# Hybrid streaming encoder trunk on eight cores: ScalarE's root table ahead of y's squares, one chunk fewer rounded ahead of the fourth seam, three residues moved on VectorE

## The chip, the cores and the metric

One Trainium2 chip, all 8 cores, one program on every core. The metric is device time in microseconds (us) of the slowest core, as the median of the runs shown.

## What is computed

Two layers; in each a half-step SwiGLU block, a mixer, and a second half-step SwiGLU block, each between RMSNorms:

```
h = h + 0.5 * rms(swiglu(rms(h)))         # ffn, 2816 wide
h = h + rms(w_out @ sum_b sigmoid(gate_b) * P_b(branch_b))   # mixer: pool, attention, conv branches
h = h + 0.5 * rms(swiglu(rms(h)))         # ffn
```

The model width is 1024. There are 512 prompt frames and 8 x 16 sample frames; each core has 128 rows (x_main). For the first ffn and the first mixer it also has 64 rows of history (the "halo", held in `hh`). All arithmetic is fp32.

## The kernel before

**Phases and chunks.** The program runs six phases, ffn, mix, ffn, ffn, mix, ffn (numbered p = 0 to 5). All weights come as one stream of 186 chunks of 1 MB: 33 for an ffn, 27 for a mixer. In this text a chunk is named by its place in its phase: mixer chunk 0 is the first of a mixer, chunks 19 to 22 are the branch projections (C_BRANCH, two for each half of the output), 23 to 26 the output projection (C_OUT). The end of a phase is called a seam: y, the phase's output in PSUM, is squared, its mean's root is inverted, y is scaled and added to h, and h is turned and becomes the x of the next phase. The fourth seam (p = 3) lies between the first ffn of layer 2 and its mixer; the second and the fifth (p = 1, 4) end a mixer.

**What one chunk costs each engine.** A weight is split into two rounded parts. SyncE's queue loads a chunk into one of 11 `raw` buffers, in order, and waits only for the buffer to come free (L246 to L251). ScalarE rounds the chunk into one of 4 `w_hi` buffers (`his`, L767 to L777, the cast on L776). VectorE subtracts, and `w_lo` stands where `raw` was (`los`, L1028 to L1036, the subtraction on L1034). TensorE then runs the chunk: a pass of w_hi over the rounded x (x_hi) and over its rest (x_lo), L386, which waits for `hi_made`; and after it a pass of w_lo over x_hi, L392, which waits for `lo_made` (L389). Both semaphores count chunks. A halo pass (L401) follows where there is halo. When its last matmul is done, the chunk counts as used (`chunk_used`), and its raw buffer and, four chunks on, its w_hi buffer come free.

**What sets the order.** Each engine runs its own instruction list in order, written out by hand. `his(n)` and `los(n)` go on rounding up to, not including, chunk n, so where such a call stands and with which n decides what ScalarE and VectorE do ahead of the next wait. A call whose chunks are done already does nothing. AHEAD = 4.

- ScalarE's `y_stat` (L819 to L837) ends a phase: `his` up to two chunks into the next phase, the square of y's first half when all chunks but the last are used (L827), a dummy root that loads the root table (L829), the square of the second half when the last chunk is used (L831), the root (L835).
- VectorE's `add_y` (L1076 to L1095): `los` into the next phase, by SEAM_LO two chunks after an ffn and one after a mixer; then y times its gain (L1089, each half after its square), the reciprocal (L1092), and the addition to h in four pieces (L1095).
- TensorE spends a seam on ten matmuls that keep it busy (`keep_warm`, L410), and then turns h (L436).
- The next phase opens on ScalarE with x_hi (L797), a `his` up to chunk 2 of the phase, and h's own square and root (`x_stat`, L804); on VectorE with x_lo (L1053), `los` up to chunk 2, and the reciprocal of that root (`x_inverse`, L1070, semaphore `inv_made`). In a mixer ScalarE then waits for `inv_made` (L910) ahead of its next `his`.
- `add_yh` (L1097 to L1106) is the halo's seam, once, on VectorE at the start of the first mixer: sum, gain, a wait for ScalarE's root, reciprocal, and hh. TensorE turns hh (L445) between mixer chunks 2 and 3, and after chunk 3 come the halo passes.
- The merge is the end of a mixer. On VectorE `branch(0)` gates and sums the first half of the branch outputs (its last step is L1293), `branch(1)` the second half. After each, TensorE turns the sum (L741), ScalarE rounds it (L1009), and VectorE makes its rest (`merged_low`, L1298). TensorE's order is: chunks 19, 20, 21, turn of half 0, chunk 22, chunk 23, turn of half 1, chunks 24, 25, 26.

Of the kernel before, what the change touches and what calls it, by code (L numbers as in the profile page):

```python
# [24 lines left out]
ACT = mybir.ActivationFunctionType  # L25
# [31 lines left out]
C_KVP, C_CX, C_Q, C_BG, C_GATE = 0, 2, 4, 6, 7  # L57
NGATE = 3 * D // BANK
C_BRANCH = C_GATE + 2 * NGATE
C_OUT = C_BRANCH + 4  # L60
MIX_CHUNKS = [(KQ, BANK)] * 6 + [(KD, CW)] + [(KQ, BANK)] * (2 * NGATE + 4 + 4)
PHASES = ["ffn", "mix", "ffn"] * DEPTH
CHUNK_SHAPES = [s for ph in PHASES for s in (FFN_CHUNKS if ph == "ffn" else MIX_CHUNKS)]
PHASE0 = [sum(len(FFN_CHUNKS if q == "ffn" else MIX_CHUNKS) for q in PHASES[:i]) for i in range(len(PHASES) + 1)]
# [6 lines left out]


AHEAD, MID_LO = 4, 3
SEAM_LO = {"ffn": 2, "mix": 1}

WARM, FIRST_WARM = 10, (6, 6)

# [16 lines left out]
def trunk_kernel(nc, x_main, x_halo, weights, g_post, b_gate, sinks, params, w_pool, k_ext, v_ext, s_pool, s_conv,  # L94
                 cache_rows, ident_in, mask_in, band_main, band_halo, band_state, shift_main, shift_halo, shift_state,
                 o_y, o_kvp, o_e, o_cache):
    with ExitStack() as ctx:
# [3 lines left out]
        def sb(name, cols, dt=F32, over=None, skip=0):  # L101

            if over is None:
                at, cursor[0] = cursor[0], cursor[0] + (4 * cols + 31) // 32 * 32
            else:
                at = place[over] + 4 * skip
            place[name] = at
            return nc.alloc_sbuf_tensor_at(name, [P, cols], dt, offset=at)
# [16 lines left out]
        eps1, eps4 = sb("eps1", 1), sb("eps4", 1)  # L125
# [89 lines left out]
        def st(i, n=P):  # L215
            return stat[0:n, i:i + 1]

        X_MS, X_RT, X_IV, Y_MS, Y_MS1, Y_RT, Y_IV = (i * len(PHASES) for i in range(7))
        XH_MS, XH_RT, XH_IV, YH, SPARE = 50, 52, 54, 56, 60
# [19 lines left out]
        with nc.Block() as block:  # L239
# [524 lines left out]
            def _(act):  # L764
                split = [0]

                def his(upto):  # L767

                    while split[0] < min(upto, NCHUNK):
                        c = split[0]  # L770
                        n = CHUNK_SHAPES[c][0] * CHUNK_SHAPES[c][1]
                        act.wait_ge(loaded[c % NR], 16 * (c // NR + 1))

                        if c >= NHI:
                            act.wait_ge(chunk_used, c - NHI + 1)
                        act.copy(w_hi[c % NHI][:, 0:n], raw[c % NR][:, 0:n]).then_inc(hi_made, 1)  # L776
                        split[0] += 1  # L777
# [41 lines left out]
                def y_stat(p):  # L819

                    ffn = PHASES[p] == "ffn"
                    c_end = PHASE0[p + 1]
                    b, scale = (0, 2 * D ** -0.5) if ffn else (4, D ** -0.5)
                    his(c_end - 2 + AHEAD)

                    act.wait_ge(chunk_used, c_end - 1)
                    act.activation(square[:, 0:BANK], ps[:, b, :], ACT.Square, scale=scale, accum_out=st(Y_MS + p)).then_inc(y0_square, 1)  # L827

                    act.activation(st(SPARE), eps1[:, :], ACT.Sqrt)  # L829
                    act.wait_ge(chunk_used, c_end)  # L830
                    act.activation(square[:, BANK:], ps[:, b + 1, :], ACT.Square, scale=scale, accum_out=st(Y_MS1 + p)).then_inc(y1_square, 1)  # L831
                    act.wait_ge(y1_square, p + 1)

                    act.wait_ge(y0_eps, p + 1)
                    act.activation(st(Y_RT + p), st(Y_MS1 + p), ACT.Sqrt, bias=st(Y_MS + p)).then_inc(y_root, 1)  # L835
                    if p == 0:
                        act.copy(low_y[0:H, :], ps[H:P, 4:6, :].rearrange("p b n -> p (b n)")).then_inc(y_low, 1)  # L837
# [178 lines left out]
                for l in range(DEPTH):  # L1016
                    ffn(2 * l, 3 * l)
                    y_stat(3 * l)
                    mixer(l, 3 * l + 1)
                    y_stat(3 * l + 1)  # L1020
                    ffn(2 * l + 1, 3 * l + 2)
                    y_stat(3 * l + 2)

            @block.vector
            def _(dve):
                split = [0]

                def los(upto):  # L1028

                    while split[0] < min(upto, NCHUNK):  # L1030
                        c = split[0]
                        n = CHUNK_SHAPES[c][0] * CHUNK_SHAPES[c][1]
                        dve.wait_ge(hi_made, c + 1)
                        dve.tensor_tensor(w_lo[c % NR][:, 0:n], raw[c % NR][:, 0:n], w_hi[c % NHI][:, 0:n].bitcast(F32),  # L1034
                                          ALU.subtract).then_inc(lo_made, 1)
                        split[0] += 1  # L1036
# [3 lines left out]
                def own(ins):  # L1040

                    ins.then_inc(dve_step, 1)
                    steps[0] += 1
                    dve.wait_ge(dve_step, steps[0])
# [31 lines left out]
                def add_y(p):  # L1076

                    c_end = PHASE0[p + 1]
                    ffn = PHASES[p] == "ffn"
                    b = 0 if ffn else 4  # L1080
                    los(c_end + SEAM_LO[PHASES[p]])
                    dve.wait_ge(g_spread, 2 * (p + 1))
                    for half in range(2):
                        cols = slice(half * BANK, (half + 1) * BANK)

                        dve.wait_ge((y0_square, y1_square)[half], p + 1)
                        if half == 0:
                            dve.tensor_tensor(st(Y_MS + p), st(Y_MS + p), (eps4 if ffn else eps1)[:, :], ALU.add).then_inc(y0_eps, 1)
                        y = dve.tensor_tensor(y_gain[:, cols], ps[:, b + half, :], g_row[:, cols], ALU.mult)  # L1089
                    own(y)  # L1090
                    dve.wait_ge(y_root, p + 1)
                    own(dve.reciprocal(st(Y_IV + p), st(Y_RT + p)))  # L1092
                    for pair in range(PAIRS):
                        cols = slice(2 * pair * P, 2 * (pair + 1) * P)
                        dve.scalar_tensor_tensor(h[:, cols], y_gain[:, cols], st(Y_IV + p), h[:, cols], ALU.mult, ALU.add).then_inc(h_ready, 1)  # L1095

                def add_yh():  # L1097

                    dve.wait_ge(y_low, 1)
                    y = ps[0:H, 4:6, :].rearrange("p b n -> p (b n)")  # L1100
                    dve.tensor_tensor(y_h[0:H, :], y, low_y[0:H, :], ALU.add).then_inc(y_sum, 1)
                    dve.wait_ge(y_sum, 1)
                    own(dve.tensor_tensor(low_y[0:H, :], y_h[0:H, :], g_row[0:H, :], ALU.mult))
                    dve.wait_ge(yh_root, 1)
                    own(dve.reciprocal(st(YH + 2, H), st(YH + 1, H)))
                    dve.scalar_tensor_tensor(hh[0:H, :], low_y[0:H, :], st(YH + 2, H), hh[0:H, :], ALU.mult, ALU.add).then_inc(hh_ready, 1)  # L1106
# [60 lines left out]
                def mixer(m, p):  # L1167
                    c0, s, halo = PHASE0[p], p, m == 0
# [62 lines left out]
                    def split_mix(cols, src, hi_sem, lo_sem, n=m):  # L1231
                        dve.wait_ge(hi_sem, n + 1)
                        dve.tensor_tensor(mix_lo[:, cols], src, mix_hi[:, cols].bitcast(F32), ALU.subtract).then_inc(lo_sem, 1)
# [43 lines left out]
                    los(c0 + C_GATE + 11 + AHEAD)  # L1277
                    for t in range(2):
                        split_mix(slice((2 + 2 * t) * P, (4 + 2 * t) * P), ps[:, 2 + t, 0:2 * P], att_hi, att_lo, 2 * m + t)
                    los(c0 + C_BRANCH + AHEAD)  # L1280

                    def branch(n):

                        b_pool, b_conv = ((4, 6), (7, 1))[n]
                        cols = [slice(b * D + n * BANK, b * D + (n + 1) * BANK) for b in range(3)]
                        dve.wait_ge(chunk_used, c0 + C_BRANCH + 2 * n + 1)
                        dve.wait_ge(sig_done, 2 * m + 1 + n)
                        dve.tensor_tensor(part[0], ps[:, b_pool, :], sig[:, cols[0]], ALU.mult)
                        own(dve.tensor_tensor(part[2], ps[:, b_conv, :], sig[:, cols[2]], ALU.mult))
                        own(dve.tensor_tensor(merged[n], part[0], part[2], ALU.add))  # L1290
                        dve.wait_ge(chunk_used, c0 + C_BRANCH + 2 * n + 2)
                        own(dve.tensor_tensor(part[1], ps[:, (5, 0)[n], :], sig[:, cols[1]], ALU.mult))
                        dve.tensor_tensor(merged[n], merged[n], part[1], ALU.add).then_inc(merged_made, 1)  # L1293

                    def merged_low(n):
                        dve.wait_ge(mg_hi_made, 2 * m + n + 1)
                        cols = slice(n * BANK, (n + 1) * BANK)
                        dve.tensor_tensor(mg_lo[:, cols], ps[:, 2 + n, :], mg_hi[:, cols].bitcast(F32), ALU.subtract).then_inc(mg_lo_made, 1)  # L1298

                    branch(0)  # L1300
                    los(c0 + C_BRANCH + 1 + AHEAD)
                    merged_low(0)
                    branch(1)
                    los(c0 + C_BRANCH + 2 + AHEAD)
# [172 lines left out]
```

## Time and profile before

| what | value |
|---|---|
| median of 3 runs | 688.97 us (688.04 to 708.66) |
| profiled execution | 694.33 us, of which 692.5 us span of its slowest core (core 2) |
| spans of the eight cores in it | 685.3 to 692.5 us |
| busy: TensorE, VectorE, ScalarE | 673.2, 546.4, 479.1 us |
| DMA, mean over the span | 290 GB/s |

A row of a timeline below reads: start, duration, engine, line, operation, output<-input, count, and in brackets the engine's idle time ahead of it and what ended that. PE is TensorE, DVE VectorE, ACT ScalarE. All are of core 2, where no core is named.

### The profile page before, as it was taken

What the parts mean: (1) busy time and instruction counts of PE and PEld (TensorE: products, weight loads), DVE (VectorE), ACT (ScalarE), POOL (GpSimd) and SP (SyncE); (2) the same over time, 40 slices, a digit from 0 to 9 for tenths busy, and PEclk for the clock granted to TensorE, in tenths of its full rate; (3) what the DMA queues carried; (4) which work ended last, traced back from release to release, by engine and by line L of the source; (5) the groups of instructions that cost most, each with busy time, mean ns of one, the idle gap of its engine ahead of it and who ended that gap; (6) DMA issues with size and microseconds to landing.
All of it is one profiled execution on the core that took longest, in us unless ns stands there. A gap on an engine that the chain in (4) does not pass through costs nothing.

```text
span 692.5 us, 8492 instructions; the slowest of 8 cores (685.3 to 692.5 us)
## 1 busy us (share of the span) xinstructions
PE 673.2 (97%) x3395; PEld 543.2 (78%) x3395; DVE 546.4 (79%) x466; ACT 479.1 (69%) x493; POOL 62.6 (9%) x89
## 2 busy tenths in 40 slices
PE   6999999999999999999999999999799999999996
PEld 4888888888787677788888788888587777788885
DVE  2686776644777677999998799886798689999984
ACT  4965556444595667798777797666777696887762
POOL 1312400000360000010000100000430000000000
PEclk9999999999999999999999999999999999999999
DMA  8999996666369976999999999999999999999950
GB/s 245 324 323 319 329 321 219 224 212 218 119 207 322 292 237 209 327 293 324 337 336 337 335 331 336 332 339 331 337 328 329 338 335 320 298 333 342 340 178 30
DMA packets 29735, 200.58 MB, mean 290 GB/s; under 512 B 4432, under 2 KB 4592, under 8 KB 5872
## 3 DMA queue, kind: packets, MB, share of 16 engines
q1 hardware_dynamic: 27584, 196.46, 85.7%
q0 software_dynamic: 2112, 3.58, 1.7%
q8 instruction: 27, 0.44, 0.3%
q14 instruction: 12, 0.10, 0.0%
HBM read 198.71 MB, written 1.54 MB: 289 GB/s over the span
## 4 chain that ended last, share of the span: by engine, by line
PE 83%; DVE 8%; DMA 5%; issue 2%; ACT 1%; SPq 0%; DVEq 0%
PE ps L386 43%; PE ps L392 21%; PE ps L401 10%; DMA raw<-weights 4%; DVE w_lo L1034 3%; DMA hh<-x_halo 2%; PE ps L467 1%; PE ps L638 1%; PE ps L436 1%; PE ps L636 1%; PE ps L410 1%; DVE y_gain L1089 1%; PE ps L671 1%; PE ps L686 1%; ACT w_hi L776 1%
## 5 line engine op out<-in xcount | busy, mean ns | idle before, releaser
L1034 DVE TENSOR_TENSOR w_lo<-raw,w_hi 128x2048 fp32r<-128x2048 f32 x186 | 423.0, 2300 | 75.6 <-ACT w_hi L776 75.3
L776 ACT CAST w_hi<-raw 128x2048 fp32r<-128x2048 f32 x186 | 351.8, 1914 | 99.7 <-PE ps L392 38.9
L386 PE MATMUL ps<-w_hi,x_hi 128*128 128x512 f32 (+1 forms) x576 | 215.8, 390 | 0.0
L386 PE MATMUL ps<-w_hi,x_lo 128*128 128x512 f32 (+1 forms) x576 | 208.3, 377 | 0.0
L392 PE MATMUL ps<-w_lo,x_hi 128*128 128x512 f32 (+1 forms) x576 | 146.6, 379 | 0.8 <-DVE w_lo L1034 0.8
L386 PEld LDWEIGHTS ps<-w_hi,x_hi 128*128 128x128 f32 x576 | 109.3, 191 | 19.4 <-issue 0.7
L386 PEld LDWEIGHTS ps<-w_hi,x_lo 128*128 128x128 f32 x576 | 109.2, 190 | 17.7
L392 PEld LDWEIGHTS ps<-w_lo,x_hi 128*128 128x128 f32 x576 | 102.9, 189 | 21.0 <-DVE w_lo L1034 1.6
L386 PE MATMUL ps<-w_hi,midt_hi 128*128 128x512 f32 x176 | 69.8, 397 | 0.0
L386 PE MATMUL ps<-w_hi,midt_lo_t 128*128 128x512 f32 x176 | 69.5, 395 | 0.0
L279 POOL PARTITION_BROADCAST g_row<-sc x12 | 13.7, 1141 | 407.4 <-DVE h L1095 299.7
L392 PE MATMUL ps<-w_lo,midt_hi 128*128 128x512 f32 x176 | 48.0, 394 | 0.0
L392 PEld LDWEIGHTS ps<-w_lo,midt_hi 128*128 128x128 f32 x176 | 33.1, 188 | 7.8
L386 PEld LDWEIGHTS ps<-w_hi,midt_hi 128*128 128x128 f32 x176 | 33.2, 189 | 7.4
L386 PEld LDWEIGHTS ps<-w_hi,midt_lo_t 128*128 128x128 f32 x176 | 33.2, 188 | 7.4
L401 PE MATMUL ps<-w_hi,x_halo 128*128 128x512 f32 (+1 forms) x112 | 28.1, 376 | 0.0
L401 PE MATMUL ps<-w_lo,x_halo 128*128 128x512 f32 (+1 forms) x112 | 27.9, 374 | 0.0
L401 PEld LDWEIGHTS ps<-w_hi,x_halo 128*128 128x128 f32 x112 | 20.4, 191 | 3.9
L401 PEld LDWEIGHTS ps<-w_lo,x_halo 128*128 128x128 f32 x112 | 20.1, 188 | 3.8
L1152 DVE SCALAR_TENSOR_TENSOR mid_both<-ps,stat,silu_both 128x512 f32<-128x512 f32 (+1 forms) x24 | 16.9, 705 | 5.7 <-PE ps L392 4.8
L797 ACT ACTIVATE x_hi<-ps,prm 128x128 fp32r<-128x128 f32 x48 | 13.1, 383 | 12.0 <-PE ps L436 12.0
L1124 DVE TENSOR_TENSOR midt_lo_t<-ps,midt_hi 128x512 fp32r<-128x512 f32 (+1 forms) x24 | 15.4, 643 | 7.4 <-ACT midt_hi L858 7.4
(196 smaller groups left out, 552.0 us busy)
## 6 DMA issues: line engine op xcount, KB each, us to landing
raw<-weights SPq DMA_DIRECT2D x186, 1024.0 KB, 14.7
h<-x_main SPq DMA_DIRECT2D x1, 512.0 KB, 4.2
att<-k_ext POOLq DMA_DIRECT2D x4, 128.0 KB, 7.1
vx<-v_ext POOLq DMA_DIRECT2D x2, 256.0 KB, 9.9
o_kvp<-kvp POOLq DMA_DIRECT2D x2, 256.0 KB, 9.4
o_y<-h SPq DMA_DIRECT2D x2, 256.0 KB, 2.1
hh<-x_halo SPq DMA_DIRECT2D x1, 256.0 KB, 11.3
b_main<-band_main POOLq DMA_DIRECT2D x1, 256.0 KB, 13.0
```

What stands on the lines that cost most here:

```text
L279: pool.partition_broadcast(g_row[:, n * BANK:(n + 1) * BANK], at).then_inc(g_spread, 1)
L386: pe.matmul(out, xs(part, k), column(hi, c, k, cols), start=first and part == 0, stop=False)
L392: mm = pe.matmul(out, xs(0, k), column(lo, c, k, cols), start=False, stop=last)
L401: mm = pe.matmul(out, xs(k), column(part, c, k, cols), start=first and is_hi, stop=last and not is_hi)
L410: pe.matmul(bank(b), tile_of(wide, 0), wide[:, 0:BANK], start=True, stop=True)
L436: t = pe.transpose(bank(b, P, k * P), tile_of(h, 2 * pair + k), ident[:, :])
L467: t = pe.transpose(bank(6, P, i * P), mid[j % 2][:, i * P:(i + 1) * P], ident[:, :])
L776: act.copy(w_hi[c % NHI][:, 0:n], raw[c % NR][:, 0:n]).then_inc(hi_made, 1)
L797: x = act.mul(x_hi[:, k * P:(k + 1) * P], ps[:, b, i * P:(i + 1) * P], g_col(s, k))
L1034: dve.tensor_tensor(w_lo[c % NR][:, 0:n], raw[c % NR][:, 0:n], w_hi[c % NHI][:, 0:n].bitcast(F32), ALU.subtract).then_inc(lo_made, 1)
L1124: dve.tensor_tensor(midt_lo_t[:, cols], ps[:, 6, 0:FFN_BLOCKS[j]], midt_hi[:, cols].bitcast(F32), ALU.subtract).then_inc(midt_lo_made, 1)
L1152: dve.scalar_tensor_tensor(mid[j % 2][:, 0:w], ps[:, 2 * (j % 2) + 1, 0:w], st(X_IV + s), silu_t[j % 2][:, 0:w], ALU.mult, ALU.mult).then_ ...
```

## The change

SEAM_AHEAD gives ScalarE's reach for each seam: it is 2 as before but for p = 3, where it is 1. SEAM_LO becomes a list too; it differs from before at p = 3 alone, 1 for 2. The dummy root, which loads the root table, goes ahead of that `his` in all six seams. In `add_yh` a `los` up to mixer chunk 3 goes between the gain and the wait for the root; ahead of it two chunks of the mixer are done, so it does chunk 2, which stood behind hh. In the merge the `los` ahead of `branch(0)` ends one chunk earlier (it has nothing left to do) and the one behind `branch(0)` too, so chunk 22's residue moves behind `branch(0)` and chunk 23's behind `branch(1)`, in both layers.

```diff
-SEAM_LO = {"ffn": 2, "mix": 1}
+SEAM_AHEAD = [2, 2, 2, 1, 2, 2]
+SEAM_LO = [2, 1, 2, 1, 1, 2]
...
                     b, scale = (0, 2 * D ** -0.5) if ffn else (4, D ** -0.5)
-                    his(c_end - 2 + AHEAD)
+                    act.activation(st(SPARE), eps1[:, :], ACT.Sqrt)
+                    his(c_end + SEAM_AHEAD[p])
 
                     act.wait_ge(chunk_used, c_end - 1)
                     act.activation(square[:, 0:BANK], ps[:, b, :], ACT.Square, scale=scale, accum_out=st(Y_MS + p)).then_inc(y0_square, 1)
-
-                    act.activation(st(SPARE), eps1[:, :], ACT.Sqrt)
                     act.wait_ge(chunk_used, c_end)
...
-                    los(c_end + SEAM_LO[PHASES[p]])
+                    los(c_end + SEAM_LO[p])
...
                     own(dve.tensor_tensor(low_y[0:H, :], y_h[0:H, :], g_row[0:H, :], ALU.mult))
+                    los(PHASE0[1] + C_CX + 1)
                     dve.wait_ge(yh_root, 1)
...
-                    los(c0 + C_BRANCH + AHEAD)
+                    los(c0 + C_BRANCH + AHEAD - 1)
...
                     branch(0)
-                    los(c0 + C_BRANCH + 1 + AHEAD)
+                    los(c0 + C_BRANCH + AHEAD)
                     merged_low(0)
                     branch(1)
                     los(c0 + C_BRANCH + 2 + AHEAD)
```

## Rows read from the trace of the kernel before

**Rows 1.** The page, busy us (share of the span) and instructions of TensorE.

```profile
PE 673.2 (97%) x3395; PEld 543.2 (78%) x3395; DVE 546.4 (79%) x466; ACT 479.1 (69%) x493; POOL 62.6 (9%) x89
```

**Rows 2.** Waits of TensorE: line, waited for, us in total, times, longest.

```profile
PE ps L436 <- DVE h L1095: 4.9, 3, 4.4
```

**Rows 3.** Timeline of ScalarE, fourth seam.

```profile
485.98 1.91 ACT L776 CAST w_hi<-raw 128x2048 fp32r<-128x2048 f32 x1 [1.52 <-DMA raw<-weights]
...
488.48 1.28 ACT L829 ACT_TABLE_LOAD   x1
...
489.89 0.58 ACT L831 ACTIVATE square<-ps 128x512 f32<-128x512 f32 x1
```

**Rows 4.** Timeline of VectorE, fourth seam.

```profile
484.49 2.29 DVE L1034 TENSOR_TENSOR w_lo<-raw,w_hi 128x2048 fp32r<-128x2048 f32 x1 [0.23 <-ACT w_hi L776]
...
490.20 1.28 DVE L1089 TENSOR_TENSOR y_gain<-ps,g_row 128x512 f32<-128x512 f32 x2
```

**Rows 5.** Timeline of TensorE, fourth seam.

```profile
485.38 2.44 PE L410 MATMUL ps<-x_hi 128*128 128x512 f32 x10
492.25 1.97 PE L436 MATMUL ps<-ident,h 128*128 128x128 f32 x8 [4.43 <-DVE h L1095]
...
496.39 1.09 PE L392 MATMUL ps<-w_lo,x_hi 128*128 128x512 f32 x4
```

**Rows 6.** Timeline of TensorE on core 3, fourth seam.

```profile
489.00 1.68 PE L436 MATMUL ps<-ident,h 128*128 128x128 f32 x8 [2.00 <-DVE h L1095]
```

**Rows 7.** Timeline of TensorE, halo's seam.

```profile
187.24 1.21 PE L392 MATMUL ps<-w_lo,x_hi 128*128 128x512 f32 x4 [0.82 <-DVE w_lo L1034]
```

**Rows 8.** Timeline of all engines, third seam.

```profile
388.34 0.60 ACT L831 ACTIVATE square<-ps 128x512 f32<-128x512 f32 x1 [0.59 <-PE ps L392]
...
390.53 1.62 PE L436 MATMUL ps<-ident,h 128*128 128x128 f32 x8
...
391.00 2.18 ACT L797 ACTIVATE x_hi<-ps,prm 128x128 fp32r<-128x128 f32 x8 [1.64 <-PE ps L436]
...
393.84 1.07 PE L392 MATMUL ps<-w_lo,x_hi 128*128 128x512 f32 x4
```

**Rows 9.** Timelines of all engines, second seam.

```profile
283.07 5.54 ACT L776 CAST w_hi<-raw 128x2048 fp32r<-128x2048 f32 x3
...
290.85 0.60 ACT L831 ACTIVATE square<-ps 128x512 f32<-128x512 f32 x1
...
293.29 1.62 PE L436 MATMUL ps<-ident,h 128*128 128x128 f32 x8 [0.21 <-DVE h L1095]
```

**Rows 10.** Timeline of all engines, merge of the first layer.

```profile
275.71 0.66 PE L741 MATMUL ps<-ident,mid_both 128*128 128x128 f32 x4 [0.54 <-DVE mid_both L1293]
...
277.78 0.68 DVE L1298 TENSOR_TENSOR x_lo<-ps,x_hi 128x512 fp32r<-128x512 f32 x1
...
280.80 1.07 PE L392 MATMUL ps<-w_lo,x_hi 128*128 128x512 f32 x4
...
281.14 0.69 DVE L1293 TENSOR_TENSOR mid_both<-mid_both,silu_both 128x512 f32<-128x512 f32 x1
```

**Rows 11.** Windows: busy (count) of PE, PEld, DVE, ACT, POOL; PEclk, DMA share, GB/s.

```profile
488.00:492.00 4.00, 0.00 (x0) 0.00 (x0) 3.93 (x6) 2.83 (x7) 0.00 (x0) 0.96 0.96 330
492.00:494.00 2.00, 1.75 (x9) 1.53 (x9) 1.75 (x6) 1.02 (x5) 0.52 (x1) 0.50 1.00 356
...
296.00:300.00 4.00, 4.00 (x19) 3.29 (x18) 3.71 (x6) 3.97 (x5) 1.24 (x3) 1.00 0.76 283
```

**Rows 12.** Timelines of ScalarE and of TensorE, start of the second mixer.

```profile
496.75 5.53 ACT L776 CAST w_hi<-raw 128x2048 fp32r<-128x2048 f32 x3 [0.23 <-DVE stat L1070]
...
504.57 1.07 PE L392 MATMUL ps<-w_lo,x_hi 128*128 128x512 f32 x4
```

**Rows 13.** Timelines of ScalarE and of TensorE, first gates of the second mixer.

```profile
522.61 0.37 ACT L947 COPY d_t<-ps 128x256 f32<-128x256 f32 x1
...
524.12 0.65 PE L622 MATMUL ps<-d_t,wp 64*64 64x128 f32 x8
```

## The prediction, made before the changed kernel ran

> **What bounds the kernel now.** First the page: TensorE is busy for 97% of the span [rows 1], so a saving elsewhere counts only where TensorE waits. Then its waits: the largest that the change touches is for h at the seams, 4.9 us in three waits, 4.4 of it in one [rows 2]. The timelines put that one at the fourth seam. ScalarE waits there for the load of mixer chunk 1, casts it from 485.98, loads the root table, and squares y's second half only at 489.89 [rows 3]. VectorE has chunk 0's residue done at 486.78 (484.49 + 2.29), then makes chunk 1's, and starts y times its gain at 490.20 [rows 4]. TensorE's warming matmuls end at 487.82, the turn of h starts at 492.25, after 4.43 us of nothing [rows 5]. Core 2, the slowest, has this wait at its longest; core 3 waits 2.00 us [rows 6]. The reader should see one thing in all of it: rounding for later stands ahead of what the seam needs.
>
> **The halo's seam (hh).** TensorE waits 0.82 us for the w_lo pass of mixer chunk 2 [rows 7], whose residue stands behind hh. It moves ahead of hh, into ScalarE's root. VectorE's work is the same, only ordered otherwise: hh is later by at most a residue (2.29 [rows 4]), and TensorE, which ends its pass a microsecond earlier, needs it then. Gain between 0 (hh takes the place of the residue) and the 0.82 of the row; I take 0.8, as VectorE fills with the residue a wait that it had for ScalarE's root. GpSimd's broadcasts wait for hh too and start later by as much; their reader is the mixer's first gate, far behind.
>
> **The table load ahead of the casts.** In the ffn seams it was hidden already: at the third, the square of the second half waits 0.59 for TensorE after the load [rows 8]. It moves 1.48 us (1.28 load [rows 3], 0.20 dummy, an estimate from the gap to the square at 489.89) to a place where ScalarE waits for TensorE or a load. Zero there. In the second and fifth seam it delays casts: three end at 288.61 (283.07 + 5.54); with 1.48 more and a square (0.60 [rows 8] and some 0.1 for reading its sum, an estimate) ScalarE is free at 290.80, and the second square started at 290.85 [rows 9]. So zero by 0.05 us; it costs at most 1.5 per seam. I take 0. The Trainium skill, "ScalarE: Activation LUTs", section "What ACT_TABLE_LOAD costs", adds a drain of 1.38 us to a load of 1.28. By that page each of these two seams would be some 1.3 us later (an estimate), 2.6 in all. The trace does not agree: from load to the square behind the dummy it is 1.41 us [rows 3].
>
> **The merge, twice.** Removed: the residue ahead of branch(0), and with it TensorE's 0.54 us at the turn of half 0, which then starts at 275.17 [rows 10]. But chunk 23's residue goes behind branch(1), and chunk 23 is what TensorE runs right after. Step by step: turn 0.66 [rows 10], ScalarE's pass over 128x512, 0.60 by its like [rows 8], so merged_low(0) starts at 276.5 instead of 277.78. From its start to the end of branch(1) it took 4.05 us (281.83 - 277.78) [rows 10], so branch(1) ends at 280.55, and the residue, 2.29 [rows 4], at 282.8. TensorE's w_lo pass of chunk 23 started at 280.80; 0.54 earlier, 280.26, is when it now asks. It stands 2.5 us and goes on at 282.8, 2.0 later than before. Behind it wait the turn of half 1, and all output chunks. Chunk 24's residue ends 2.2 later, at 285.0, ahead of its own pass (the rest of chunk 23, the turn and a w_hi pass take over 3 us), so nothing more is lost. At the second seam the turn came 2.44 us after the second square (293.29 - 290.85), as VectorE still made residues [rows 9]; at the third it takes 2.19 [rows 8]. With VectorE's last residues only 1.3 to 1.5 later and the square 2.0 later, 0.25 comes back: +1.75 per layer. The bounds are -0.54 (the residue would be early) and +2.3 (all of it, with no wait removed).
>
> **TensorE's clock in that wait.** At the fourth seam the granted clock was 0.96 while TensorE idled, and 0.50, the lower of its levels of 1.2 and 2.4 GHz, when it resumed [rows 11]. From turn to the first w_lo pass it took 4.14 us there (496.39 - 492.25) [rows 5] against 3.31 at the third seam [rows 8]: 0.83 dearer. The merge's wait is 2.5 us, and at the fourth seam the mean of 0.96 over 488 to 492 puts the fall near 491.7, almost 4 us into the wait, so I take 0, at most 0.83 each. The Trainium skill, "TensorE: Matmul & The Clock Gate", section "Part 1: The HAM clock gate (the "warmup" mystery)", says that an idle TensorE is put back to its lower clock. These rows agree, and whether 2.5 us is enough is the fourth rival.
>
> **The fourth seam.** With one chunk less ahead, y's gain starts when chunk 0's residue ends, 486.78; from there to the turn was 2.05 (492.25 - 490.20) [rows 4, 5], so the turn starts at 488.8, with 1.0 us of idleness and at full clock: first w_lo pass at 492.1 against 496.39 [rows 5], 4.25 gained. What is late next: chunk 1's cast now stands behind x_hi. x_hi starts 0.47 after the turn and takes 2.18 [rows 8], so the cast (1.91 [rows 3]) ends at 493.3, its residue at 495.6; behind that residue VectorE holds the reciprocal, for which ScalarE waits ahead of chunk 2's cast (that wait shows before too, 0.23 [rows 12]). That cast runs 495.8 to 497.7, the residue to 500.0. TensorE waits in chunks 1 and 2, runs chunk 2's w_lo pass at 500.0 and chunk 3's 2.73 later (a third of 504.57 - 496.39) at 502.7, where it was 504.57 [rows 12]. Left: 1.85; given back: 2.4. Then a second limit: TensorE takes up d_t at 524.12, and ScalarE has it at 522.98, behind casts that wait for loads [rows 13]. The loads run at full rate and come no earlier, so only 1.1 is left on core 2. A core like core 3 gains 2.0 and some 0.1 of clock, and gives back 2.4: it loses 0.3.
>
> **The sum.** Halo's seam -0.8, first merge +1.75: +0.95 at the second seam. The DMA share is 0.76 in 296 to 300 [rows 11]: the queue ran dry, so loads after it hang on buffers that TensorE frees, and come 0.95 later too. Fourth seam -1.1, second merge +1.75: +1.6 on core 2, and +3.0 (0.95 + 0.3 + 1.75) on a core like core 3. Against the profiled execution, 694.33 (a span of 692.5 and 1.8 around it), core 2 would give 695.9. That execution is 5.4 above the median, 688.97, and core 2's long wait is part of why; I take a middle, +2.3, and carry it to the median: 691.3. Its own range is 689.5 to 693.5.
>
> **Rivals.** (1) The fourth seam keeps what it wins: 0.95 - 4.25 + 1.75 = -1.55, so 687.4. For it: that wait is the longest on the slowest core. Against: the reciprocal behind the residue. (2) The merge is free, and only the waits go: -0.8 - 0.54 - 1.1 - 0.54 = -3.0, so 686.0. For it: TensorE waited at both turns for VectorE. Against: lists run in order, and chunk 23's residue is two calls behind. (3) The load in the mixer seams is late, as there is just 0.05 to spare: 2.6 more, 693.9. (4) Slower: TensorE's clock falls in the merge's wait. By the fourth seam's 0.83 for each, 1.7 more: 693.0. It passes 2% only if the lower level lasted: 13.8 - 2.3 = 11.5 us lost, half of 23 us at the lower level, 11.5 after each wait, where the 0.83 of the fourth seam are 1.7 us at that level; against it also speaks that nearly four idle microseconds passed there before the fall. That the change does nothing is part of the forecast, for the load in the ffn seams.
>
> **How the numbers follow.** Forecast 0.57, rivals 0.17, 0.10, 0.06 and 0.10, of which 0.03 for a clock that stays low. The range 686.0 to 694.5 takes in all prices, and leaves out some 0.15. 2% is 13.8 us, about what a measurement of this kernel can tell from no change; only a lasting low clock gets there upwards (0.03), and downwards no sum does: all waits of rows 2 together are 4.9. 0.02 for what I missed.
>
> **What would show it.** In the changed profile: a wait of TensorE on L392 for VectorE's w_lo of about 2.5 us in each merge, and none at L741; the w_lo wait of rows 7 gone; the fourth seam's turn about 1 us behind the warming matmuls, at full clock, and then waits for w_hi and w_lo in mixer chunks 1 and 2 of together some 2.4; no table load between y's two squares. No wait on L392 in the merges would make the sum wrong by 3.5, and a start of mixer 2 without waits would by 2.

## The result, and the profile after

The changed kernel takes 695.07 us (median of four runs, 694.09 to 696.25) against 688.5 for the kernel before in the same set of runs: a ratio of 1.0100, interval 1.0087 to 1.0112. That is 6.6 us slower, where 2.3 slower was forecast; the time lies just past 694.5, the upper end of the range. The change is well under 2%, but clear of the noise, and it is a loss. The profiled execution is one of the four, 694.09, with a span of 692.3 us on core 6 and 690.3 to 692.3 over all cores. Many lines have moved by one: TensorE's passes are L387 and L393, the turns L437 and L742; VectorE's residues are still made on L1034. In two of the experiments below nearly every execution had some cores at a lower clock for a long stretch, which the kernel before has at times too, so these two have no ratio and are read on the other cores.

The page's line of busy times, against [rows 1]:

```profile
PE 674.4 (97%) x3395; PEld 543.4 (78%) x3395; DVE 545.5 (79%) x466; ACT 478.7 (69%) x493; POOL 61.6 (9%) x89
```

The counts of instructions are the same, and the totals say nothing. The waits of TensorE (core 6), against [rows 2], do; a row gives line, what was waited for, us in total, times, longest.

```profile
PE ps L393 <- DVE w_lo L1034: 5.4, 4, 2.3
...
PE ps L387 <- ACT w_hi L777: 0.8, 1, 0.8
PE ps L402 <- DVE x_halo L1066: 0.2, 1, 0.2
```

The wait for h at the seams and the one at half 0's turn are gone. Four waits for a residue stand in their place, two of them of 2.3 us. The timeline of TensorE, core 0, shows where (start, duration, engine, line; in brackets the idle time ahead); the last row is the turn of h at the second seam. It answers to [rows 9, 10].

```profile
272.63 0.60 PE L742 MATMUL ps<-ident,mid_both 128*128 128x128 f32 x4
...
277.49 0.40 PE L387 MATMUL ps<-w_hi,x_lo 128*128 128x512 f32 x1
280.21 1.51 PE L393 MATMUL ps<-w_lo,x_hi 128*128 128x512 f32 x4 [2.33 <-DVE w_lo L1034]
281.52 1.05 PE L742 MATMUL ps<-ident,mid_both 128*128 128x128 f32 x4
...
293.85 1.62 PE L437 MATMUL ps<-ident,h 128*128 128x128 f32 x8
```

VectorE, same core, shows why: chunk 23's residue starts only when the last step of branch(1) is done, and chunk 24's follows in the same row.

```profile
277.26 0.69 DVE L1294 TENSOR_TENSOR mid_both<-mid_both,silu_both 128x512 f32<-128x512 f32 x1
277.87 4.49 DVE L1034 TENSOR_TENSOR w_lo<-raw,w_hi 128x2048 fp32r<-128x2048 f32 x2
```

The turn of half 1 takes 1.05 us, where core 6, shown below, takes 0.60. The windows say what that is (core 0; stretch, length, busy us and counts of TensorE, its weight loads, VectorE, ScalarE and GpSimd, granted clock, DMA share, GB/s):

```profile
278.00:280.00 2.00, 0.00 (x0) 0.00 (x0) 2.00 (x1) 0.00 (x0) 0.00 (x0) 1.00 0.98 291
280.00:282.00 2.00, 1.79 (x7) 1.40 (x8) 2.00 (x2) 0.00 (x0) 0.00 (x0) 0.72 1.00 328
282.00:284.00 2.00, 2.00 (x7) 1.70 (x6) 1.12 (x3) 1.39 (x2) 0.00 (x0) 0.50 1.06 352
284.00:286.00 2.00, 2.00 (x9) 1.61 (x8) 2.00 (x1) 1.98 (x2) 0.00 (x0) 0.93 0.77 262
```

On this core the clock is still full while TensorE idles; it falls once TensorE works again, is at the lower level (0.50, 1.2 of 2.4 GHz) through 282 to 284, and is back by 286. Core 6, with the same wait, kept its clock:

```profile
281.61 0.60 PE L742 MATMUL ps<-ident,mid_both 128*128 128x128 f32 x4
...
292.62 1.62 PE L437 MATMUL ps<-ident,h 128*128 128x128 f32 x8
```

From half 1's turn to the next turn of h it took 11.01 us (292.62 - 281.61), core 0 12.33 (293.85 - 281.52). In this execution the clock fell on seven of eight cores in the first merge, and on core 6 alone in the second, so once on every core.

The fourth seam and the start of the second mixer on TensorE, core 0, against [rows 5, 12, 13]:

```profile
486.08 2.46 PE L411 MATMUL ps<-x_hi 128*128 128x512 f32 x10
488.46 1.62 PE L437 MATMUL ps<-ident,h 128*128 128x128 f32 x8
...
495.53 1.20 PE L393 MATMUL ps<-w_lo,x_hi 128*128 128x512 f32 x4 [0.46 <-DVE w_lo L1034]
497.55 0.50 PE L387 MATMUL ps<-w_hi,x_hi 128*128 128x512 f32 x1 [0.81 <-ACT w_hi L777]
...
499.98 1.20 PE L393 MATMUL ps<-w_lo,x_hi 128*128 128x512 f32 x4 [0.33 <-DVE w_lo L1034]
...
522.43 0.65 PE L623 MATMUL ps<-d_t,wp 64*64 64x128 f32 x8
```

The turn follows the warming matmuls at once, and the waits come in chunk 1 (0.46) and chunk 2 (0.81 and 0.33). ScalarE, core 0:

```profile
488.94 2.18 ACT L798 ACTIVATE x_hi<-ps,prm 128x128 fp32r<-128x128 f32 x8 [1.65 <-PE ps L437]
490.96 1.96 ACT L777 CAST w_hi<-raw 128x2048 fp32r<-128x2048 f32 x1
...
495.59 5.51 ACT L777 CAST w_hi<-raw 128x2048 fp32r<-128x2048 f32 x3 [1.30 <-DVE stat L1070]
```

And VectorE, core 0:

```profile
492.94 2.53 DVE L1034 TENSOR_TENSOR w_lo<-raw,w_hi 128x2048 fp32r<-128x2048 f32 x1 [1.18 <-ACT w_hi L777]
495.40 0.15 DVE L1070 RECIPROCAL stat<-stat 128x1 f32<-128x1 f32 x1
```

Chunk 1's cast waits out x_hi, its residue holds back the reciprocal, and ScalarE stands 1.30 us for that ahead of chunk 2's cast: the chain of the prediction.

### The profile page after: what moved, and what is told of

Read it like the earlier page. It is cut to its first block, busy times and chain, and to the rows that moved or that the text cites. A ratio compares the mean times of both kernels' runs of the same rounds, so it can differ in the third digit from the quotient of the medians.

```text
span 692.3 us, 8492 instructions; the slowest of 8 cores (690.3 to 692.3 us)
## 1 busy us (share of the span) xinstructions
PE 674.4 (97%) x3395; PEld 543.4 (78%) x3395; DVE 545.5 (79%) x466; ACT 478.7 (69%) x493; POOL 61.6 (9%) x89
## 4 chain that ended last, share of the span: by engine, by line
PE 91%; DVE 5%; DMA 1%; ACT 1%; issue 0%; SPq 0%; DVEq 0%
PE ps L387 48%; PE ps L393 24%; PE ps L402 10%; DVE w_lo L1034 2%; DMA hh<-x_halo 1%; PE ps L468 1%; PE ps L411 1%; PE ps L639 1%; PE ps L637 1%; PE ps L437 1%; PE ps L672 1%; PE ps L687 1%; ACT w_hi L777 1%; DVE h L1095 0%; PE ps L682 0%
## 5 line engine op out<-in xcount | busy, mean ns | idle before, releaser
L1034 DVE TENSOR_TENSOR w_lo<-raw,w_hi 128x2048 fp32r<-128x2048 f32 x186 | 421.3, 2295 | 70.3 <-ACT w_hi L777 69.8
L387 PE MATMUL ps<-w_hi,x_hi 128*128 128x512 f32 (+1 forms) x576 | 216.5, 392 | 0.9 <-ACT w_hi L777 0.8
L387 PE MATMUL ps<-w_hi,x_lo 128*128 128x512 f32 (+1 forms) x576 | 209.1, 379 | 0.0
L393 PE MATMUL ps<-w_lo,x_hi 128*128 128x512 f32 (+1 forms) x576 | 146.8, 380 | 5.4 <-DVE w_lo L1034 5.4
L387 PEld LDWEIGHTS ps<-w_hi,x_hi 128*128 128x128 f32 x576 | 109.3, 191 | 21.1 <-ACT w_hi L777 1.8
L393 PEld LDWEIGHTS ps<-w_lo,x_hi 128*128 128x128 f32 x576 | 103.0, 190 | 26.5 <-DVE w_lo L1034 7.2
L387 PEld LDWEIGHTS ps<-w_hi,x_lo 128*128 128x128 f32 x576 | 109.8, 191 | 17.9
L387 PE MATMUL ps<-w_hi,midt_hi 128*128 128x512 f32 x176 | 69.8, 397 | 0.0
L387 PE MATMUL ps<-w_hi,midt_lo_t 128*128 128x512 f32 x176 | 69.5, 395 | 0.0
L393 PE MATMUL ps<-w_lo,midt_hi 128*128 128x512 f32 x176 | 48.0, 394 | 0.0
L393 PEld LDWEIGHTS ps<-w_lo,midt_hi 128*128 128x128 f32 x176 | 33.2, 188 | 7.8
L387 PEld LDWEIGHTS ps<-w_hi,midt_hi 128*128 128x128 f32 x176 | 33.2, 189 | 7.4
L387 PEld LDWEIGHTS ps<-w_hi,midt_lo_t 128*128 128x128 f32 x176 | 33.2, 188 | 7.4
L881 ACT ACTIVATE silu_both<-ps,stat 128x512 f32<-128x512 f32 (+1 forms) x24 | 15.6, 652 | 9.7 <-PE ps L393 9.6
```

The costliest lines, as they stand in the source:

```text
L387: pe.matmul(out, xs(part, k), column(hi, c, k, cols), start=first and part == 0, stop=False)
L393: mm = pe.matmul(out, xs(0, k), column(lo, c, k, cols), start=False, stop=last)
L881: act.activation(silu_t[j % 2][:, 0:w], ps[:, 2 * (j % 2), 0:w], ACT.Silu, scale=st(X_IV + s)).then_inc(silu_done, 1)
```

## The experiments

All start from the kernel before, but for two that start from the changed one. The table lays the profiles side by side: us between starts of TensorE's instructions, worked out by subtraction from rows like the ones above. "Half 0" and "half 1" are the two turns of the first layer's merge, "d_t" is the second mixer's take-up of d_t for its first gates. The cores of one execution agree within 0.1 us wherever the clock holds; where it fell, on seven cores of the changed kernel, their range stands behind.

| stage | before, taken again | changed | merge filled | fourth seam alone | late cast | first merge line |
|---|---|---|---|---|---|---|
| first turn of h to turn of hh | 10.88 | 9.75 | 9.75 | 10.88 | 9.75 | 10.88 |
| turn of hh to first gates | 32.81 | 33.31 | 33.31 | 32.81 | 33.32 | 32.81 |
| first gates to half 0 | 54.49 | 53.79 | 53.79 | 54.49 | 54.49 | 53.79 |
| half 0 to half 1 | 6.18 | 8.61, 8.60 to 9.31 | 8.61 | 6.18 | 6.18 | 7.33 |
| half 1 to second seam's turn | 11.39 | 11.01, 11.89 to 12.65 | 11.02 | 11.39 | 11.39 | 11.39 |
| fourth seam's turn to d_t | 31.32 | 33.97 | 33.99 | 33.97 | 31.67 | 31.32 |

**The kernel before, once more.** No edit.

> The kernel before, unchanged, for another profile. Theory (the profile that I read was no ordinary one: loads were late at the fourth seam): third seam's turn to the fourth's 97.2 to 97.3 us on most cores, no wait for h of over 0.3 us there, span 685 to 687. Rival (the waits of 0.7 to 4.4 us are there in every run): 98 to 101.7.

It took 688.62. From the third to the fourth seam's turn it took 97.24 to 97.36 us on every core, where the profile shown of before has 98.0 to 101.7. TensorE, core 4:

```profile
484.86 2.46 PE L410 MATMUL ps<-x_hi 128*128 128x512 f32 x10
487.25 1.62 PE L436 MATMUL ps<-ident,h 128*128 128x128 f32 x8
...
493.28 1.07 PE L392 MATMUL ps<-w_lo,x_hi 128*128 128x512 f32 x4
...
496.10 1.21 PE L392 MATMUL ps<-w_lo,x_hi 128*128 128x512 f32 x4
...
518.57 0.65 PE L622 MATMUL ps<-d_t,wp 64*64 64x128 f32 x8
```

There is no wait at the seam to remove. The profiles below that leave this seam as it was agree: wherever the clock held, the stage took 97.24 to 97.36, but for 98.03 on one core (core 7 of the run with the merge's first line). What ScalarE waited for ahead of the seam, from 440 to 488, says what differs; first this execution, core 4, the only one of its cores that waits for a load there:

```profile
ACT w_hi L776 <- DMA raw<-weights: 1.8, 2, 1.1
```

and then the profile shown of before, core 2:

```profile
ACT w_hi L776 <- DMA raw<-weights: 17.5, 14, 2.2
```

So loads came late to ScalarE again and again in that execution, and the 1.52 us in [rows 3] is one of these waits; they delay chunk 1's cast, and the seam with it. The load rate of these microseconds does not tell the two apart: from 440 to 484 it is 336 GB/s on core 2, and 334 on core 0 of the execution taken again, which waits for no load there. Why the loads were late in that execution stays open.

**The fourth seam alone.**

```diff
-                    his(c_end - 2 + AHEAD)
+                    his(c_end + SEAM_AHEAD[p])
...
-                    los(c_end + SEAM_LO[PHASES[p]])
+                    los(c_end + SEAM_LO[p])
```

> The kernel before with one chunk, not two, rounded ahead of the fourth seam, nothing else. My theory: on a core with a short wait there it loses what the second mixer's start gives back: the turn comes 0.7 to 2 us earlier, the first gates of the mixer are 2.6 later relative to the turn, so +1 to +2 in the time, 689.5 to 690.5. Rival (it gains, and the merge alone carries the loss): -1 to -2. Rival (my forecast's size): +0.3.

Ratio 1.0043 (1.0027 to 1.0058), some 3.0 us slower, where +1 to +2 was expected: the turn does not come earlier. The stage from the seam's turn to d_t grew by 2.65, and nothing else moved. The edit buys nothing where the wait is not there, and gives back what the chain above costs.

**The same edit, with the cast moved behind y's root and the reciprocal ahead of the residue,** in a kernel that has hh's edit too:

```diff
                     act.activation(st(Y_RT + p), st(Y_MS1 + p), ACT.Sqrt, bias=st(Y_MS + p)).then_inc(y_root, 1)
+                    his(c_end + 2)
...
-                    los(c0 + 2)
+                    if halo:
+                        los(c0 + 2)
                     x_inverse(s)
```

> The kernel before with chunk 2's residue ahead of hh, one chunk ahead of the fourth seam as in the changed kernel, but chunk 1 cast behind y's root instead of behind x_hi, and in the second mixer the reciprocal ahead of chunk 1's residue. Theory (the loss at the second mixer's start is the cast behind x_hi and the reciprocal behind the residue): fourth turn to the first pool groups falls from 33.97 us to 31.3 to 31.8, time 687.6 to 688.2. Rival (one chunk less ahead costs its residue wherever the cast stands): 33 to 34, time 690 and over.

Ratio 0.9988 (0.9977 to 0.9999). ScalarE, core 6, casts chunk 1 where it had stood idle, and waits 0.23 for the reciprocal, not 1.30:

```profile
484.48 1.89 ACT L777 CAST w_hi<-raw 128x2048 fp32r<-128x2048 f32 x1
...
490.03 5.53 ACT L777 CAST w_hi<-raw 128x2048 fp32r<-128x2048 f32 x3 [0.23 <-DVE stat L1072]
```

The stage is back to 31.67, 2.3 less than with the seam's edit as it stands. So nearly all of the cost is the order of cast, residue and reciprocal, not the smaller reach as such. The kernel is ahead of before by hh's edit alone: at the seam it is still 0.35 behind (31.67 against 31.32).

**The root table's load alone.**

```diff
+                    act.activation(st(SPARE), eps1[:, :], ACT.Sqrt)
                     his(c_end - 2 + AHEAD)
...
-                    act.activation(st(SPARE), eps1[:, :], ACT.Sqrt)
```

> The kernel before with the root table's load ahead of the casts, nothing else. My theory: no change within 0.3 us, as the load hides behind TensorE in the ffn seams and the casts behind it are in time by 0.05 us in the mixer seams. Rival (the load delays y's second square in the two mixer seams): +1.5 to +2.7.

Ratio 1.0002 (0.9991 to 1.0014). The second seam on ScalarE, core 7:

```profile
284.43 1.28 ACT L824 ACT_TABLE_LOAD   x1
285.73 0.20 ACT L824 ACTIVATE stat<-eps 128x1 f32<-128x1 f32 x1
285.83 3.71 ACT L776 CAST w_hi<-raw 128x2048 fp32r<-128x2048 f32 x2
289.44 0.60 ACT L828 ACTIVATE square<-ps 128x512 f32<-128x512 f32 x1
...
290.28 0.60 ACT L830 ACTIVATE square<-ps 128x512 f32<-128x512 f32 x1 [0.15 <-PE ps L392]
```

The second square still waits 0.15 for TensorE, so the load and the casts are through in time.

**The residue ahead of hh alone.**

```diff
                     own(dve.tensor_tensor(low_y[0:H, :], y_h[0:H, :], g_row[0:H, :], ALU.mult))
+                    los(PHASE0[1] + C_CX + 1)
                     dve.wait_ge(yh_root, 1)
```

> The kernel before with chunk 2's residue ahead of hh, nothing else. My theory: -0.8 to -1.0 us, the wait of TensorE on that residue, kept to the end. Rival (hh takes its place, or the gain is lost in later waits for loads): 0.

Ratio 0.9993 (0.9983 to 1.0004): by itself not to be told from nothing, but the profile has it. The turn of hh comes 1.13 earlier (9.75 for 10.88), the first gates 0.63 earlier (43.06 for 43.69). Part of what is lost in between is that the halo's passes now catch up with their x; in the changed kernel, core 0:

```profile
189.38 1.20 PE L402 MATMUL ps<-w_hi,x_halo 128*128 128x512 f32 x4 [0.21 <-DVE x_halo L1066]
```

**The changed kernel without the merge's edit.** Both lines are put back.

> The changed kernel with the merge's order of before. Theory (the parts add up): the fourth seam's +2.6 to +3.0, the halo's -0.5, the root 0: 690.6 to 691.0 beside 688.4. Rival (the merge and the seam interact through the loads): under 689.5.

Ratio 1.0025 (1.0014 to 1.0036), 690.44 us. By the stages it should be -0.63 + 2.65 = +2.0, or 1.0029. The rest of the loss, 4.6 us by the medians (695.07 - 690.44) and 5.2 by the ratios (0.0075 of 688.5), is the merge's.

**The merge's edit alone.** Both lines of the diff, in the kernel before.

> The kernel before with the merge's edit alone. My theory: it carries most of the loss. TensorE stands 2.3 us for chunk 23's residue in each merge, about +2.0 net at the turn of half 1 in each layer, 0.3 comes back at the seam, and where the clock falls in that wait some 1.2 more: +3.5 with no fall, +5 to +6 with a fall in one or two merges on most cores, so 693 to 694.5 beside 688.5. Rival (the fourth seam carries the loss): not over +2.5, no fall of the clock without the other edits.

No ratio; one execution has 694.01 beside 687.8 to 688.9 of before. On the four cores that kept their clock otherwise, half 0 to half 1 took 9.0 to 9.5 in the first merge, and from half 0 to the seam's turn it took 21.15 to 21.26 in both merges, where it is 19.62 with the clock held (8.61 + 11.01): it fell in both, on all four.

**The merge's two lines, one at a time.** The first alone (residues of chunks 22 and 23 both between branch(0) and merged_low(0)):

```diff
-                    los(c0 + C_BRANCH + AHEAD)
+                    los(c0 + C_BRANCH + AHEAD - 1)
```

> The kernel before with the first line of the merge's edit alone: the residues of chunks 22 and 23 both stand between branch(0) and merged_low(0). Theory (this line takes TensorE's wait of 0.54 at the turn of half 0 and delays merged_low(0) by some 0.5, for which TensorE then waits as long): between -0.3 and +0.6 per layer, no wait over 1 us at chunk 23, clock 1.00: 688.0 to 689.6. Rival (moving a residue behind branch(0) is what costs): +3 and over.

Ratio 1.0016 (1.0006 to 1.0026). Half 0 starts 0.70 earlier and half 1 is 1.15 later after it, +0.45 per layer, as merged_low(0) stands behind two residues. TensorE, core 6, has short waits for both:

```profile
277.38 0.50 PE L386 MATMUL ps<-w_hi,x_hi 128*128 128x512 f32 x1 [0.56 <-DVE x_lo L1298]
...
280.75 0.66 PE L741 MATMUL ps<-ident,mid_both 128*128 128x128 f32 x4 [0.35 <-DVE mid_both L1293]
```

The second alone (chunk 22's residue where it was, chunk 23's behind branch(1)):

```diff
                     branch(0)
-                    los(c0 + C_BRANCH + 1 + AHEAD)
+                    los(c0 + C_BRANCH + AHEAD)
                     merged_low(0)
```

> The kernel before with the second line of the merge's edit alone: chunk 22's residue stays ahead of branch(0), chunk 23's goes behind branch(1). Theory (the loss is chunk 23's residue behind branch(1) alone): TensorE waits over 2 us at chunk 23's w_lo pass in both merges, the 0.54 at the turn of half 0 stays, the clock falls on most cores: +5 to +7, 693.5 to 695.5. Rival (chunk 22's residue behind branch(0) has its share): under +3.

No ratio here either (its lowest execution took 696.09). Core 0 has the long wait again, 2.39 us, and the wait at half 0's turn as before, 0.53, so chunk 23's residue behind branch(1) is what makes it. The two lines do not add up. On the cores whose clock held in the first merge, half 0 comes after 54.49, half 1 8.67 after it and the seam's turn 11.02 after that, 74.18 in all for 72.06 before (54.49 + 6.18 + 11.39): 2.12 per layer for the second line alone. Both lines together cost 1.35 (worked out below), so the first line, +0.45 by itself, takes 0.77 off when it stands beside the second.

**The merge's wait filled.** The changed kernel, with nine matmuls into a bank that is not used then, ahead of the wait for chunk 23's residue:

```diff
+                    if ahead:
+                        ahead()
                     pe.wait_ge(lo_made, c + 1)
...
+                                  ahead=(lambda: keep_warm(9, mg_hi, 6)) if n == 0 and i == 0 else None)
```

> The changed kernel with nine matmuls more into an unused PSUM bank between chunk 23's w_hi and w_lo pass, so that TensorE is busy in the wait for chunk 23's residue, and nothing else moved. Theory (the clock falls in that wait and costs more there): granted clock 1.00 through both merges on all cores, turn of half 1 to the seam's turn of h 11.0 to 11.1 us everywhere, about 1 to 1.5 us off the changed kernel's 695.1, to 693.6 to 694.1; the wait itself and its 2 us stay. Rival (the wait alone, no price of the clock): 695.1, unchanged.

Ratio 1.0064 (1.0050 to 1.0078), 693.07 us: less than the changed kernel by 2.0 (by the ratios 2.5, 0.0036 of 688.5), with nothing else altered. TensorE, core 0:

```profile
277.25 2.20 PE L413 MATMUL ps<-x_hi 128*128 128x512 f32 x9
279.74 1.22 PE L395 MATMUL ps<-w_lo,x_hi 128*128 128x512 f32 x4 [0.29 <-DVE w_lo L1037]
280.80 0.60 PE L744 MATMUL ps<-ident,mid_both 128*128 128x128 f32 x4
...
291.81 1.62 PE L439 MATMUL ps<-ident,h 128*128 128x128 f32 x8
```

The pass still starts when the residue is there, but it takes 1.22 and not 1.51, the turn 0.60 and not 1.05, and the next turn of h is 11.01 away (291.81 - 280.80), on every core and in both merges. The window of that core:

```profile
280.00:282.00 2.00, 2.00 (x12) 1.62 (x12) 1.89 (x1) 0.57 (x2) 0.00 (x0) 1.00 1.06 328
```

## Why the prediction was wrong, step by step

**The fourth seam: the step that failed.** "I take a middle, +2.3, and carry it to the median" carried to the median a wait that the profiled execution had and ordinary ones do not. That execution was 5.4 above the median, and the prediction put part of this down to core 2's wait, yet it kept the gain in the sum: -1.1 and +0.3, -0.4 in the middle. The kernel before, taken again, has no such wait, so the seam's edit has no gain to make, and the 2.65 that it gives back stands alone: 3.05 of the 4.3 by which the forecast was off. The give-back itself was read rightly (2.4 forecast), with the right chain. Chunk 2's w_lo pass was forecast 11.2 after the turn (500.0 - 488.8) and came 11.52 after it (499.98 - 488.46), 8.85 in the kernel before. The d_t limit never came into play.

**The clock in the merge's wait: the second step that failed.** It was taken as 0, because at the fourth seam the fall came almost 4 us into core 2's wait [rows 11]. In the first merge it fell after 2.33 us idle, on seven of eight cores. The trace of before could have said so: at the fourth seam the clock fell there on seven cores, which waited 1.95 to 4.43 us, and held on core 0, which waited 0.73. Core 3, whose wait of 2.00 us is [rows 6], by windows:

```profile
487.00:489.00 2.00, 0.00 (x1) 0.00 (x0) 1.93 (x6) 0.61 (x3) 0.00 (x0) 1.00 1.01 324
489.00:491.00 2.00, 2.00 (x10) 1.32 (x11) 2.00 (x7) 1.52 (x7) 0.77 (x1) 0.86 0.99 356
491.00:493.00 2.00, 2.00 (x6) 1.56 (x5) 1.30 (x6) 1.97 (x6) 1.61 (x4) 0.50 0.96 328
```

The price was bounded at 0.83; it is 1.60: the two stages from half 0 to the seam take 21.22 (8.89 + 12.33) on core 0, and 19.62 (8.61 + 11.01) with the clock held on core 6, as with the wait filled (8.61 + 11.02). The merge costs 1.35 without the fall (53.79 + 8.61 + 11.02 against 54.49 + 6.18 + 11.39 is 73.42 against 72.06) and 2.95 with it. The fourth rival had this mechanism, at half its price.

**The merge's wait itself** was right in place and size: 2.5 forecast, 2.33 measured in both merges. Its net was forecast at +1.75 and is +1.35, since half 1's turn comes 1.73 later (8.61 - 6.18 - 0.70), not 2.0, and the seam gives 0.38 back, not 0.25. Over two merges that is 0.8 too much, which hid a part of the two errors above.

**The halo's seam:** -0.8 forecast, -0.63 measured; 1.13 was won at the turn of hh and 0.50 given back by the first gates (33.31 for 32.81), which the prediction did not see; 0.21 of it is listed as a wait for the halo's x.

**The table load:** 0 forecast, and none found. By the page "ScalarE: Activation LUTs" of the Trainium skill, section "What ACT_TABLE_LOAD costs", two seams would have been later by 2.6 together (an estimate). The trace does not agree: the dummy starts 0.02 after the load's end (285.73 against 284.43 + 1.28), and the interval of the ratio ends at +1.0 us (0.0014 of 688).

**The sum,** with what the runs showed: -0.63 + 2.65, and for the merges 2.7 with no fall on the slowest core, 4.3 with one, 5.9 with two: +4.7, +6.3, +7.9. With the wait filled, where no clock falls, 4.4 was measured (0.0064 of 688.5); the changed kernel's 6.6 lies between one fall and two. In its profiled execution, the fastest of the four and 5.6 above before, every core had one. That the loads come later after the first merge was not tried by itself, and the sum does without it.

## What to carry to other kernels

Before a wait in one profile is counted as a gain, ask whether the execution that shows it is like the median one: its own time against the median, the spread of the same stage over the cores, and the waits for loads ahead of it say so. Before a cost is put at nothing from one core's rows, look at the same place on the other cores. When work is moved out from ahead of something late, go down the list to who needs the moved work first; here TensorE needed chunk 23's residue 2.3 us before its new place could give it. Price a new idle stretch of TensorE with the clock's fall and without, as the slowest of eight cores sets the time.

## What the hardware showed that was not expected

The granted clock fell after an idle stretch of 2.33 us on seven cores and held on the eighth, in the same execution and for the same wait; one merge later it was the other way round, one against seven. At the fourth seam of the profile shown of before it had held for most of 4.43 us [rows 5, 11]. On six other cores of that execution it fell there too, in or soon after waits of 1.95 to 3.35 us. What decides which waits are followed by a fall was not settled. In the merges of the changed kernel a fall costs about 1.6 us each time (21.20 to 21.25 from half 0 to the seam, for 19.62), and nine matmuls in the gap take it away. The Trainium skill, "TensorE: Matmul & The Clock Gate", section "HAM oscillation — how this bites in real kernels", describes a kernel whose waits between bursts of matmuls start each next burst at the lower clock. The windows of core 0 above agree with that, with 1.00 in the idle stretch and 0.72 and 0.50 in the four microseconds after it; but after its second merge's wait the same core kept 1.00.

In these traces a stop of TensorE costs more than the idle time listed for it. The three waits at the start of the second mixer are 1.60 together (0.46 + 0.81 + 0.33), and the stage is 2.65 longer: each restarted pass is listed with a longer first matmul or a smaller overlap (1.20 for 1.07 in the w_lo pass, 0.50 for 0.39 in the w_hi one), and a gap ahead of chunk 1 too short to be listed adds 0.1.
